# An encoder trunk: x loaded in two halves, and the sum of its squares ahead of the turn of memory

## What was changed

x is loaded with one DMA for each 128 tokens, the second on a semaphore of its own, and TensorE waits for each half before its turns. The copies and squares of mem on ScalarE now follow the root of the sum for x, and the turns of mem on TensorE follow that sum. The order of everything else stays.

```diff
--- before.py
+++ after.py
@@ -448,6 +448,7 @@
             [semaphore(f"{n}{l}_loaded") for l in range(DEPTH)] for n in ("s5_parameters", "small", "s5_b", "s5_c"))
         scalars_loaded = semaphore("scalars_loaded")
         consts_loaded, x_loaded, mem_loaded = semaphore("consts_loaded"), semaphore("x_loaded"), semaphore("mem_loaded")
+        x_later_loaded = semaphore("x_later_tokens_loaded")
         route_loaded = signal("route_loaded", 7, 16)
         route_cleared = semaphore("route_cleared")
         half_turned = semaphore("half_turned")
@@ -604,7 +605,8 @@
 
 
             sp.dma_start(ident[:], a["c_ident"]).then_inc(x_loaded, 16)
-            sp.dma_start(view(arena, 0, TT, D), a["x"][0].rearrange("(k p) d -> p k d", p=P)).then_inc(x_loaded, 16)
+            for t in range(TT):
+                sp.dma_start(view(arena, 0, TT, D)[:, t], a["x"][0][t * P:(t + 1) * P]).then_inc(x_later_loaded if t else x_loaded, 16)
             sp.dma_start(view(arena, 2048, TT, D), a["mem"][0].rearrange("(k p) d -> p k d", p=P)).then_inc(mem_loaded, 16)
             for l in range(DEPTH):
                 begin_layer(up_loaded)
@@ -811,6 +813,10 @@
                 if l:
                     for i in range(4):
                         s5_turned(l, "s5_bT", bT, 0, i)
+                root(l, ("mix_sum", 0), D)
+                if l:
+                    for i in range(4):
+                        s5_turned(l, "s5_cT", cT, 4, i)
                 else:
                     for i in range(4):
                         sc.wait_ge(mem_turned, i + 1)
@@ -818,11 +824,6 @@
                         src = psum[:, i, :].rearrange("p (k t) -> p k t", k=4)
                         sc.activation(memT[tile], src, ACT.Identity).then_inc(mem_copied, 1)
                         sc.activation(mem_sq[tile], src, ACT.Square).then_inc(mem_copied, 1)
-                root(l, ("mix_sum", 0), D)
-                if l:
-                    for i in range(4):
-                        s5_turned(l, "s5_cT", cT, 4, i)
-                else:
                     sc.wait_ge(par_turned, 1)
                     sc.activation(par_all[:, 0, :], psum[:, 7, 0:P], ACT.Identity).then_inc(par_copied, 1)
                     s5_columns(l, psum[:, 6, 0:P])
@@ -1712,8 +1713,8 @@
                     ins = pe.transpose(psum[:, i, k * P:(k + 1) * P], src[:, i // 2, c:c + P], ident[:])
                 ins.then_inc(signal, 1)
 
-            pe.wait_ge(x_loaded, 2 * 16)
             for i in range(4):
+                pe.wait_ge(*((x_later_loaded, 16) if i // 2 else (x_loaded, 2 * 16)))
                 turn_raw(view(arena, 0, TT, D), i, x_turned)
             pe.wait_ge(set_up, 1)
 
@@ -1876,17 +1877,16 @@
                     pe.wait_ge(*ready["s5_b"](l, 1))
                     for i in range(4):
                         s5_turn(1024, 0, i)
-                else:
-                    pe.wait_ge(mem_loaded, 16)
-                    for i in range(4):
-                        pe.wait_ge(x_copied, i + 1)
-                        turn_raw(view(arena, 2048, TT, D), i, mem_turned)
                 total_x(("mix_sum", 0), first_sq, lambda n: x_squared(l, n))
                 if l:
                     pe.wait_ge(*ready["s5_c"](l, 1))
                     for i in range(4):
                         s5_turn(4096, 4, i, last=("s5_bT", i + 1))
                 else:
+                    pe.wait_ge(mem_loaded, 16)
+                    for i in range(4):
+                        pe.wait_ge(x_copied, i + 1)
+                        turn_raw(view(arena, 2048, TT, D), i, mem_turned)
                     pe.wait_ge(small_loaded[0], 15 * 16)
                     pe.transpose(psum[:, 7, 0:P], par_rows[:, 0, :], ident[:]).then_inc(par_turned, 1)
                     s5_columns(l, psum[:, 6, 0:P])
```

## What the kernel has to compute

```python
def rmsnorm(x, g):
    x32 = x.astype(F32)
    y = x32 * lax.rsqrt(jnp.mean(x32 * x32, axis=-1, keepdims=True) + EPS)
    return (y * g.astype(F32)).astype(x.dtype)

mem_n = rmsnorm(mem, mem_norm)
for l in range(DEPTH):
    h = rmsnorm(x, mix_norm[l])
    p_a, p_s, p_m, p_h, p_g = jnp.split(h @ w_in[l], IN_SPLITS, axis=-1)
    ...
```

## Where the time went without the edit

| what | value |
|---|---|
| median of 3 runs | 1482.04 us (1481.33 to 1483.62) |
| the profiled execution's own time | 1481.7 us |
| its span | 1479.7 us |
| TensorE matmul busy (PE) | 1337.8 us, 90% |
| VectorE busy (DVE) | 750.4 us, 51% |
| ScalarE busy (ACT) | 468.3 us, 32% |
| chain of work that ended last | PE 69%, DMA 20%, DVE 7%, ACT 2% |
| granted TensorE clock, 0 to 300 us | 1.00 |

### Its profile

How to read it: one execution, slowest core, us unless ns; L and a number is a source line. 1 busy time by engine, 2 the same in 40 slices (tenths; PEclk the granted TensorE clock), 3 DMA queues, 4 the chain that set the end, 5 groups by cost and what they waited for, 6 DMA issues and landing times.

```text
span 1479.7 us, 21495 instructions
## 1 busy us (share of the span) xinstructions
PE 1337.8 (90%) x8923; PEld 1042.7 (70%) x8923; DVE 750.4 (51%) x1455; ACT 468.3 (32%) x940; POOL 34.5 (2%) x57
## 2 busy tenths in 40 slices
PE   7999999999999996777699999999999999876677
PEld 6778888866888863444478888888678898543345
DVE  6887987668832330200239868774896224010002
ACT  3633577353101320210044336762620022110002
POOL 7000000000000000000010000000000000000000
PEclk9999999999999998899899999999999999988789
DMA  9754555432276399999955454444204836999984
GB/s 238 189 134 132 181 140 143 106 129 86 83 258 222 143 383 419 421 419 419 379 184 171 113 151 120 138 136 149 93 29 161 336 115 280 408 418 419 421 351 191
DMA packets 168617, 333.26 MB, mean 225 GB/s; under 512 B 39081, under 2 KB 125687, under 8 KB 145730
## 3 DMA queue, kind: packets, MB, share of 16 engines
q1 hardware_dynamic: 165794, 326.65, 61.6%
q0 software_dynamic: 2144, 4.59, 1.3%
q10 hardware_dynamic: 576, 0.57, 0.1%
HBM read 328.76 MB, written 4.06 MB: 225 GB/s over the span
## 4 chain that ended last, share of the span: by engine, by line
PE 69%; DMA 20%; DVE 7%; ACT 2%; issue 1%; SPq 1%; DVEq 0%; ACTq 0%
PE psum L1749 44%; DMA wide<-in_moe_w_up 19%; PE psum L2180 7%; PE psum L1816 2%; PE psum L2114 2%; PE psum L2013 2%; PE psum L1976 1%; PE psum L1839 1%; PE psum L1803 1%; PE psum L2170 1%; PE psum L2209 1%; PE psum L2202 1%; PE psum L2045 1%; PE psum L1850 1%; DVE arena L1332 1%
## 5 line engine op out<-in xcount | busy, mean ns | idle before, releaser
L1749 PE MATMUL psum<-hT,ring 128*128 128x256 f32 x2464 | 542.2, 380 | 1.3 <-DVE hT L1206 1.3
L1749 PEld LDWEIGHTS psum<-hT,ring 128*128 128x128 f32 x2464 | 463.4, 189 | 76.6 <-issue 13.3
L2180 PE MATMUL psum<-wide,arena 128*32 128x256 f32 x1024 | 82.7, 494 | 99.2 <-DMA wide<-in_moe_w_up 99.2
L1640 DVE TENSOR_TENSOR arena<-arena,psum 128x256 f32<-128x256 f32 x16 | 9.8, 610 | 255.6 <-PE psum L2180 255.6
L2180 PEld LDWEIGHTS psum<-wide,arena 128*32 128x32 f32 x1024 | 39.2, 141 | 141.1 <-DMA wide<-in_moe_w_up 104.0
L1749 PE MATMUL psum<-wide,ring 128*128 128x256 f32 x512 | 113.2, 380 | 0.0
L725 ACT ACTIVATE arena<-psum 128x512 f32<-128x512 f32 (+2 forms) x76 | 41.2, 553 | 212.8 <-PE psum L1749 165.5
L1749 PEld LDWEIGHTS psum<-wide,ring 128*128 128x128 f32 x512 | 96.5, 190 | 14.2 <-issue 1.6
L998 ACT ACTIVATE arena<-psum 128x512 f32<-128x512 f32 x32 | 19.1, 597 | 264.2 <-PE psum L2170 264.2
L1332 DVE TENSOR_TENSOR_SCAN arena<-s_col,arena 128x256 f32<-128x256 f32 x128 | 81.1, 675 | 0.1
L1661 DVE COPY rope_t<-psum 128x512 f32<-128x512 f32 x16 | 11.1, 692 | 116.5 <-PE psum L2202 116.5
(11 more groups left out here) (388 smaller groups left out, 1982.0 us busy)
## 6 DMA issues: line engine op xcount, KB each, us to landing
ring<-in_w_in SPq DMA_DIRECT2D x64, 1024.0 KB, 5.8
wide<-in_moe_w_up SPq DMA_DIRECT2D x14, 4096.0 KB, 23.9
ring<-in_moe_w_down SPq DMA_DIRECT2D x48, 1024.0 KB, 18.2
gates<-in_moe_w_gate SPq DMA_DIRECT2D x32, 1024.0 KB, 19.5
ring<-in_s_w_glu SPq DMA_DIRECT2D x8, 1024.0 KB, 5.1
ring<-in_w_mix_out SPq DMA_DIRECT2D x8, 1024.0 KB, 5.0
ring<-in_xa_w_kv SPq DMA_DIRECT2D x8, 1024.0 KB, 7.0
memT<-in_moe_w_down SPq DMA_DIRECT2D x8, 1024.0 KB, 18.3
```

The lines of the kernel that those rows point to most:

```text
L1749: ins = pe.matmul(out, w[:, k, c0:c0 + m], rhs[:, k, :], start=k == 0, stop=k == nk - 1)
L2180: ins = pe.matmul(psum[rows, b, 0:FF], hg[:, k, rows], weights(e, k), start=k == 0, stop=k == KT - 1)
```

## Forecast, written ahead of the run

TensorE, in program order, was taken to bind the kernel up to the first projection: sum for x to 18.4, mem turns 22.0, small turns 23.4, mem sum 27.1 instead of 24.9; 1482.04 + 2.2 = 1484.2 us, range 1482.0 to 1486.0.

## Measured

About level: a run takes 0.26% more time than it did.

The changed kernel takes 1486.97 us (median of 13 runs, 1485.95 to 1488.10) against 1483.28 us for the kernel before (median of 13 runs, 1481.07 to 1485.06): 3.7 us longer, a ratio of 1.0026 with a 95% interval of 1.0018 to 1.0033. The profiled execution took 1487.34 us, its span is 1485.4 us.

A forecast was written before the change was run, and what follows sets the result against it.

The forecast's parts named there:

- The step that failed: Before the first projection on TensorE: the sum for x takes 3.62 us and the mem sum 3.65 us.
- the 5.0 forecast: TensorE between the two sums: turns of mem 3.54 us to 22.0, then small turns about 1.38 us to 23.4.
- the earlier half of x buys nothing: At the first loads: ScalarE's copies and VectorE's squares of x still wait for S5 work, so the squares don't move.
- The strongest way to the other side: At the first loads: small loads land sooner, S5 chain starts about 2.5 us earlier, delay more than repaid, about 1481.7 us.
- h comes sooner and that this is worth nothing: Before the first projection: root and h come some 0.8 us sooner, but the projection stands behind the mem sum.
- the delay reaches the end: After the first projection: all later work is released by it or its successors, so the 2.2 us reach the end.

## Looking back

### Why the prediction was wrong

The direction of the shift was right, its size not: the forecast was 2.2 us later, most likely within 0.2%, and 3.7 us were measured, slower by 0.26%, at 1486.97 us, beyond the range that ended at 1486.0. Of the 2.8 us between 1484.2 and 1486.97, 1.2 come from the kernel before, whose median was 1482.04 us over the 3 runs that the forecast started from and 1483.28 over 13; the rest is the delay.

**The main cause.** The new order makes TensorE wait twice, 5.17 us ahead of the sum of x's squares and 1.7 us ahead of the sum of mem's, and TensorE comes out of both waits at its lower clock, 1.2 GHz. The granted clock reads 0.50 in the mem sum; for the sum for x it is read from the pace, and with x back in one DMA, where this sum took 6.39 us, it reads 0.50 there too. The sum for x took 5.53 us instead of 3.62, the mem sum 5.41 instead of 3.65. With idle turns of the identity put into both waits, and the order left as in the change, both sums took 3.72 us, the first projection started 3.77 us sooner (25.91 us instead of 29.68), and the kernel took 1483.16 us, a ratio to the kernel before of 0.9998 (0.9989 to 1.0007). The clock thus makes nearly all of the loss that the medians can show. In the traces 3.5 us of the 4.94 are the clock's, and the order by itself costs 1.2 to 2.0 us: 1.17 as measured, and by estimate 2.0, since the squares of x happened to begin 0.83 us sooner in that trace than in the one of before (13.33 us for 14.16). The forecast of 2.2 us was near that part, and had nothing for the clock.

**The step that failed** is that the sum for x would take 3.62 us and the mem sum 3.65, their durations in the trace of the kernel before. They hold for a TensorE that had just been at work: before, the turns of mem filled the time just ahead of the sum for x. Those turns were themselves slow, 3.54 us for 16 against 1.91 us after a busy stretch, and by the time the sum began the clock was up: with the load of x split and nothing else changed, the granted clock reads 0.50 in the turns of mem, from 14 to 16 us, and 1.00 in the sum behind them, from 18 to 20, which took 3.67 us. The prediction saw that these turns fill a wait; it didn't see that they also bring up the clock for what follows. It took 3.54 us for them in their new place too, and that error hid part of the loss.

**Term by term**, of the start of the first projection in the chain of waits, by which the forecast counted: forecast 27.1 us, measured 29.84. The sum for x began at 14.35 instead of 14.8 (-0.45) and took 5.53 instead of 3.62 (+1.9). From its end to the mem sum 4.55 us passed instead of the 5.0 forecast (-0.45): the turns of mem were faster, but ScalarE's eight activations took 4 us in a row behind the root and set that stretch alone, where the prediction had them end together with TensorE's own work. The mem sum took 5.41 us instead of 3.65 (+1.8). Together +2.8, with rounding, for a difference of 2.74.

**That the earlier half of x buys nothing** held: x was turned 1.8 us sooner, its squares began only 0.65 us sooner, by as much as the S5 step parameter landed sooner (8.77 us for 9.44), and with x back in one DMA that parameter landed at 8.79 all the same. The split alone measured a ratio of 0.9994 (0.9985 to 1.0003).

**The strongest way to the other side**, small loads landing 2.5 us sooner, did not come: the S5 step parameter came 0.67 us sooner. In the traces of the other kernels it came 0.6 to 1.4 us sooner than in the trace of before, with x in one DMA and in two, so this differs from run to run.

**That h comes sooner and that this is worth nothing** missed on its first half: the forecast was 0.8 us sooner, but h, which began at 22.51 us before, began at 26.37. The root was done at 20.4, but VectorE's reciprocal came only at 24.59, behind a small copy that ScalarE makes after the eight activations on mem. The projection waited for the mem sum in any case.

**That the delay reaches the end** held: 4.95 us up to 347 us, 5.7 us at the end of the profiled pair. Over the medians it is 3.7 us, partly because the one trace of the kernel before is of an execution 1.6 us below its median.

**Neither of the two moves is harmless by itself.** With only ScalarE's order changed the kernel took 1488.09 us, ratio 1.0027 (1.0015 to 1.0039); with only TensorE's, 1486.39 us, ratio 1.0023 (1.0014 to 1.0032). Each one puts the eight copies and squares of mem behind the sum for x.

### What to carry to other kernels

Work that fills a wait of TensorE does two things: it uses the time, and it keeps or brings the clock at 2.4 GHz for what stands behind it; when such work is moved away, count the matmuls behind the new hole at up to 1.8 times their time (here 6.66 us for 3.72). A duration from a row holds only at the clock that the engine had there, so look at what TensorE did just ahead in the old order and in the new one. And before a sum is moved ahead of independent work, ask what its input waits for: here it was the S5 chain on VectorE, which neither an earlier load nor an earlier place in TensorE's program could hasten.

### What the runs showed of the hardware

- The same 16 instructions (8 f32 sums of 128x128 by 128x256) took 3.62 to 3.72 us at full clock, 5.41, 5.53, 6.39, 6.53 and 6.66 us after idle stretches, and once 4.03 us right behind 16 slow turns, so how much of a sum falls to the lower clock differed by over 1 us between runs of nearly the same order.
- After the same 1.69 us of idleness the mem sum took 5.41 us in two kernels and 3.72 in a third. One of the two (the new order with x in one DMA) and the third (ScalarE's order put back) had TensorE do the same work at nearly the same times, with the sum for x from 14.38 and 14.17 us and the mem sum from 25.32 and 25.25. With idle turns in the wait ahead of the sum for x alone, 0.90 us of idleness was followed by 5.41. The last wait alone doesn't tell the clock.
- 16 turns of 128x128 in f32 took 3.3 to 3.7 us at the start of the kernel and 1.91 us once TensorE had been busy.
- The granted clock read 1.00 in the first 20 us of the changed kernel although the pace at 15 to 18 us was that of the lower level (9 instructions in 3 us for 16), while another kernel with the same slow sum read 0.50 in the same place. At the start of a kernel the count of instructions in a window is the surer sign.
